# The dense mixer's gate and up product by Strassen's algorithm, with the sums of weight blocks on GpSimd

## The diff under test

Per chunk, tokens are halved (2 x 256), input features are halved (2 x 4 blocks of 128), and gate and up are the two halves of the output. The eight block products become seven (P1 to P7, Winograd's form of Strassen's algorithm), each 4 x 3 matmuls of 256 columns. Four sums of weight blocks per chunk (`tsum`) and four sums of activation blocks per block pair (`ssums`) come from GpSimd; ScalarE and VectorE split the sums into high and low parts, ScalarE copies P1, P5 and P6 from PSUM to SBUF (`passed`) and VectorE adds them to the later products. A chunk now has seven blocks of weights to split where it had four. The cast of the activations to 16 bits moves from VectorE to ScalarE. Loops over chunks are written out. The first two chunks run together, block by block, as the normed activations arrive. The eight spare matmuls ahead of each down product are gone, and P4 of a half's last chunk stands after the down product's first eight chunks.

```diff
-            with pe.Fori(0, HALVES) as e:
-                for f in range(FC):
...
-                    def gate_or_up(g, k):
-                        return product(bank[2 * (f % 2) + g][:, :], gu_hi[:, slot, g, k, :], gu_lo[:, slot, g, k, :],
-                                       hh[:, k, :], hl[:, k, :], k == 0, k == KC - 1)
...
+            def left(name, j):
+                if name in ("P1", "P2"):
+                    k = j if name == "P1" else HK + j
+                    return hh[:, k, 0:HT], hl[:, k, 0:HT]
+                if name == "P4":
+                    return hh[:, HK + j, HT:], hl[:, HK + j, HT:]
+                if name == "P3":
+                    return hh[:, j, HT:], hl[:, j, HT:]
+                n = ("P5", "P6", "P7").index(name)
+                return s_hi[:, n, j, :], s_lo[:, n, j, :]
+            def right(name, F, j):
+                if name in ("P1", "P2", "P3"):
+                    n = int(name[1]) - 1
+                    return gd_hi[:, F % GS, n, j, :], gd_lo[:, F % GS, n, j, :]
+                n = ("P5", "P6", "P7", "P4").index(name)
+                return gt_hi[:, F % 2, n, j, :], gt_lo[:, F % 2, n, j, :]
+            def part(name, F, j, first=False):
+                x, y = sum_banks(F)
+                out = {"P2": x[:, 0:HT], "P5": x[:, HT:], "P3": x[:, HT:]}.get(name, y[:, 0:HT])
+                (w_h, w_l), (a_h, a_l) = right(name, F, j), left(name, j)
+                pe.matmul(out, w_h, a_h, start=first and j == 0, stop=False, skip_group_check=True)
+                pe.matmul(out, w_h, a_l, start=False, stop=False, skip_group_check=True)
+                mm = pe.matmul(out, w_l, a_h, start=False, stop=j == HK - 1, skip_group_check=True)
+                if j == HK - 1:
+                    mm.then_inc(*signal("dense_mm", name, F))
...
+            def p1(F):
+                pe.wait_ge(*ready("gu_lo", "d", F))
+                if F >= 2:
+                    pe.wait_ge(*ready("dense_silu", F - 2, 1))
+                whole("P1", F, True)
+            def p2(F):
+                if F >= 2:
+                    pe.wait_ge(*ready("branch", F - 2, "x"))
+                whole("P2", F, True)
+            def p3(F):
+                pe.wait_ge(*ready("passed", F, "P5"))
+                whole("P3", F)
+            def p4(F):
+                pe.wait_ge(*ready("branch", F, "u3"))
+                whole("P4", F)
+            def p5(F):
+                pe.wait_ge(*ready("gu_lo", "t", F, 0))
+                whole("P5", F)
+            def p6(F):
+                pe.wait_ge(*ready("passed", F, "P1"))
+                whole("P6", F)
+            def p7(F):
+                pe.wait_ge(*ready("gu_lo", "t", F, 1))
+                pe.wait_ge(*ready("passed", F, "P6"))
+                whole("P7", F)
...
+            LATE = 3
...
+            for j in range(HK):
+                pe.wait_ge(*ready("hl", 0, "ffn", j))
+                for F in range(2):
+                    part("P1", F, j, True)
+                pe.wait_ge(*ready("hl", 0, "ffn", HK + j))
+                for F in range(2):
+                    part("P2", F, j, True)
+                if j >= 1:
+                    pe.wait_ge(*ready("hl", 0, "ffn", "s", j - 1))
+                    for F in range(2):
+                        part("P5", F, j - 1)
...
+            for F in range(2, NFF):
+                p1(F)
+                if F % FC != 0 and F > 2:
+                    p4(F - 1)
+                p2(F)
+                p5(F)
+                p6(F)
+                p3(F)
+                p7(F)
+                if F % FC == FC - 1:
+                    e = F // FC
+                    pe.wait_ge(D["y_added"], e * KC + KC - 4 + 1)
+                    down(e, 0, range(FC - LATE))
+                    p4(F)
+                    down(e, 0, range(FC - LATE, FC))
+                    for m in range(1, KC):
+                        pe.wait_ge(D["y_added"], e * KC + KC + m - 4 + 1)
+                        down(e, m, range(FC))
...
+            def gd_hi_part(F):
+                act.wait_ge(*ready(f"dw_loaded{F % WS}", F))
+                if F >= GS:
+                    act.wait_ge(*ready("dense_mm", "P3", F - GS))
+                act.activation(gd_hi_[:, F % GS, :], dw[:, F % WS, BLOCK:4 * BLOCK], ACT.Copy,
+                               scale=SW).then_inc(*signal("gu_hi", "d", F))
+            def gt_hi_part(F, h):
+                act.wait_ge(*ready("tsum", F, 2 * h + 1))
+                if F >= 2:
+                    act.wait_ge(*ready("dense_mm", ("P6", "P4")[h], F - 2))
+                act.activation(gt_hi_[:, F % 2, h * DM:(h + 1) * DM], tsum(F)[:, h * DM:(h + 1) * DM], ACT.Copy,
+                               scale=SW).then_inc(*signal("gu_hi", "t", F, h))
...
+            def pass_on(F, name):
+                x, y = sum_banks(F)
+                src, n = {"P1": (y[:, 0:HT], 0), "P6": (y[:, 0:HT], 1), "P5": (x[:, HT:], 2)}[name]
+                act.wait_ge(*ready("dense_mm", name, F))
+                if name == "P1" and F >= 2:
+                    act.wait_ge(*ready("dense_product", F - 2, "full"))
+                act.copy(passed[F % 2][:, n * HT:(n + 1) * HT], src).then_inc(*signal("passed", F, name))
+            def silu(F):
+                if F >= 2:
+                    act.wait_ge(*ready("dense_product", F - 2, "lo"))
+                act.wait_ge(*ready("branch", F, "x"))
+                act.activation(sg[:, F % 2, 0:HT], passed[F % 2][:, 0:HT], ACT.Silu,
+                               scale=1.0 / (SW * SX)).then_inc(*signal("dense_silu", F, 0))
+                act.wait_ge(*ready("dense_mm", "P4", F))
+                act.activation(sg[:, F % 2, HT:], sum_banks(F)[1][:, 0:HT], ACT.Silu,
+                               scale=1.0 / (SW * SX)).then_inc(*signal("dense_silu", F, 1))
...
+                for F in range(2, NFF):
+                    f = F % FC
+                    if f == 0:
+                        act.wait_ge(D["down_mm"], 2 * KC)
+                        for a in range(LEAD):
+                            wd_hi_part(F + a)
+                    pass_on(F, "P1")
+                    if F + 1 < NFF:
+                        gt_hi_part(F + 1, 0)
+                    if f > 0:
+                        silu(F - 1)
+                        act_hi_part(F - 1)
+                    pass_on(F, "P5")
+                    pass_on(F, "P6")
+                    if F + 1 < NFF:
+                        gt_hi_part(F + 1, 1)
+                    if F + 2 < NFF:
+                        gd_hi_part(F + 2)
+                        if f + 2 < FC:
+                            wd_hi_part(F + 2)
+                    if f == FC - 1:
+                        silu(F)
+                        act_hi_part(F)
...
+                for j in range(HK):
+                    if j >= 2:
+                        dve.wait_ge(*ready("hl", 0, "ffn", HK + j - 2))
+                        dve.wait_ge(*ready("tsum", "s", j - 2, 3))
+                    for k in (j, HK + j):
+                        dve.scalar_tensor_tensor(out=chunks[j % 2][k // HK], in0=xT[:, k, :],
+                                                 scalar=par(0, "norm_ffn", k), in1=rstd, op0=ALU.mult,
+                                                 op1=ALU.mult).then_inc(*signal("hf", 0, "ffn", k))
+                    if j >= 1:
+                        sums_lower(j - 1)
+                    for k in (j, HK + j):
+                        chunk_lower(k)
...
+            def gd_remainder(F):
+                dve.wait_ge(*ready("gu_hi", "d", F))
+                dve.scalar_tensor_tensor(out=gd_lo_[:, F % GS, :], in0=dw[:, F % WS, BLOCK:4 * BLOCK], scalar=SW,
+                                         in1=gd_hi_[:, F % GS, :], op0=ALU.mult,
+                                         op1=ALU.subtract).then_inc(*signal("gu_lo", "d", F))
+            def gt_remainder(F, h):
+                part = slice(h * DM, (h + 1) * DM)
+                dve.wait_ge(*ready("gu_hi", "t", F, h))
+                dve.scalar_tensor_tensor(out=gt_lo_[:, F % 2, part], in0=tsum(F)[:, part], scalar=SW,
+                                         in1=gt_hi_[:, F % 2, part], op0=ALU.mult,
+                                         op1=ALU.subtract).then_inc(*signal("gu_lo", "t", F, h))
...
+            def branch_x(F):
+                dve.wait_ge(*ready("dense_mm", "P3", F))
+                dve.wait_ge(*ready("passed", F, "P6"))
+                sums = passed[F % 2][:, 0:2 * HT]
+                dve.tensor_tensor(sums, sum_banks(F)[0][:, :], sums, ALU.add).then_inc(*signal("branch", F, "x"))
+            def branch_u3(F):
+                dve.wait_ge(*ready("dense_mm", "P7", F))
+                dve.wait_ge(*ready("passed", F, "P5"))
+                up = passed[F % 2][:, 2 * HT:]
+                dve.tensor_tensor(up, sum_banks(F)[1][:, 0:HT], up, ALU.add).then_inc(*signal("branch", F, "u3"))
+            def gated(F):
+                dve.wait_ge(*ready("dense_silu", F, 1))
```

(203 more changed lines are left out.)

164 lines of the change are left out of this document (73 added, 91 removed).

## The program it belongs to

```python
def rmsnorm(x, g):
    xf = x.astype(jnp.float32)
    y = xf * lax.rsqrt(jnp.mean(xf * xf, axis=-1, keepdims=True) + EPS)
    return (y * g.astype(jnp.float32)).astype(x.dtype)

def swiglu(x, wg, wu, wd):
    return (jax.nn.silu(x @ wg) * (x @ wu)) @ wd

# layer 0
x = x + mixer(h, ...)
h = rmsnorm(x, norm_ffn[0])
x = x + swiglu(h, ffn_w_gate[0], ffn_w_up[0], ffn_w_down[0])   # (1024, 2816) twice, (2816, 1024)
```

## Baseline

| | before |
|---|---|
| median of 3 runs | 1481.35 us |
| profiled execution, its own time | 1482.91 us |
| its span | 1481.1 us |
| TensorE busy | 1390.9 us (94%) |
| VectorE busy | 958.5 us (65%) |
| ScalarE busy | 699.4 us (47%) |
| GpSimd busy | 106.4 us (7%) |
| chain that ended last | TensorE 78%, VectorE 11%, ScalarE 6% |
| dense stage, 307.6 to 617 us: TensorE, VectorE, ScalarE, GpSimd busy | 308.4, 124.8, 78.9, 3.4 us |
| output projection and norm, 262 to 307 us: the same | 44.4, 23.7, 12.7, 22.3 us |

### One profiled run, no edit

The page is one execution under the profiler, slowest core; times in us unless marked ns, Lnnn a source line. Parts: engine busy times, 40 slices in busy tenths (PEclk is TensorE's granted clock), DMA queues, the critical chain, the costliest instruction groups (busy, mean ns, idle before and its releaser), DMA issues.

```text
span 1481.1 us, 27400 instructions
## 1 busy us (share of the span) xinstructions
PE 1390.9 (94%) x11570; PEld 903.7 (61%) x11570; DVE 958.5 (65%) x1571; ACT 699.4 (47%) x1080; POOL 106.4 (7%) x94
## 2 busy tenths in 40 slices
PE   5999889999999999999999899989999999999992
PEld 2346344434444444444464354479999999999982
DVE  6876787464520444138757874567667778888885
ACT  4345765243210332004347662375555666777662
POOL 0010400500000000220102002200000000000002
PEclk9999999999999999999999999999999999999997
DMA  5520780325220441015210001086678889889975
GB/s 194 192 86 29 250 296 9 129 98 187 100 85 0 170 170 71 0 61 191 86 43 29 1 1 57 1 328 224 229 260 301 287 301 339 325 320 345 345 279 186
DMA packets 36856, 244.62 MB, mean 165 GB/s; under 512 B 5192, under 2 KB 6216, under 8 KB 22272
## 3 DMA queue, kind: packets, MB, share of 16 engines
q1 hardware_dynamic: 29344, 216.59, 39.8%
q0 software_dynamic: 6816, 25.69, 5.3%
q10 hardware_dynamic: 576, 0.64, 0.1%
HBM read 214.37 MB, written 26.44 MB: 163 GB/s over the span
## 4 chain that ended last, share of the span: by engine, by line
PE 78%; DVE 11%; ACT 6%; issue 3%; DMA 2%; POOL 0%; ACTq 0%; SPq 0%; DVEq 0%; POOLq 0%
PE bank L993 18%; PE bank L995 18%; PE bank L994 18%; PE bank L1196 3%; ACT arena L698 3%; DVE arena L818 2%; PE bank L1242 2%; PE bank L591 2%; PE bank L592 2%; PE bank L590 2%; PE bank L556 2%; PE bank L1212 2%; DVE bank L1869 1%; PE bank L397 1%; DVE arena L1892 1%
## 5 line engine op out<-in xcount | busy, mean ns | idle before, releaser
L818 DVE SCALAR_TENSOR_TENSOR arena<-arena 128x3072 f16<-128x3072 f32 x86 | 288.8, 3358 | 77.4 <-ACT arena L698 77.1
L698 ACT ACTIVATE arena<-arena 128x3072 f16<-128x3072 f32 x86 | 237.0, 2756 | 0.1
L993 PE MATMUL bank<-arena 128*128 128x512 bf16 (+4 forms) x880 | 209.8, 261 | 3.8 <-DVE arena L818 1.8
L994 PE MATMUL bank<-arena 128*128 128x512 f16 (+4 forms) x880 | 209.7, 261 | 0.0
L995 PE MATMUL bank<-arena 128*128 128x512 bf16 (+4 forms) x880 | 209.7, 261 | 0.0
L590 PE MATMUL bank<-arena 128*128 128x128 bf16 (+5 forms) x704 | 139.9, 229 | 1.1 <-DVE arena L851 1.1
L592 PE MATMUL bank<-arena 128*128 128x128 bf16 (+5 forms) x704 | 139.9, 229 | 0.0
L591 PE MATMUL bank<-arena 128*128 128x128 f16 (+5 forms) x704 | 139.9, 229 | 0.0
L993 PE MATMUL bank<-wring_hi,arena 128*128 128x128 bf16 (+2 forms) x704 | 133.8, 226 | 5.8 <-DVE arena L818 4.9
L993 PE MATMUL bank<-hh,arena 128*128 128x512 bf16 x352 | 133.5, 379 | 1.2 <-DVE hl L1601 0.9
L993 PE MATMUL bank<-hh,wring_hi 128*128 128x512 bf16 x352 | 133.6, 380 | 0.8 <-DVE hl L1601 0.8
(11 more groups left out here) (294 smaller groups left out, 2589.9 us busy)
## 6 DMA issues: line engine op xcount, KB each, us to landing
arena<-in_ew SPq DMA_DIRECT2D x86, 1536.0 KB, 8.3
arena<-in_dw SPq DMA_DIRECT2D x22, 1536.0 KB, 6.5
wstage<-in_w_chunk SPq DMA_DIRECT2D x44, 512.0 KB, 3.6
expert_results<-iota POOLq DMA_DIRECT2D x9, 2048.0 KB, 21.2
arena<-in_cmp_w SPq DMA_DIRECT2D x2, 2048.0 KB, 9.2
expert_results<-wstage SPq DMA_DIRECT2D x7, 512.0 KB
arena<-in_w_tok SPq DMA_DIRECT2D x2, 1096.0 KB, 7.3
xT<-in_x SPq DMA_DIRECT2D x4, 512.0 KB, 6.8
```

Of the source, the lines that this page charges most:

```text
L698: act.activation(ew_hi_[:, G % EP, :], ew[:, G % ES, :], ACT.Copy, scale=SW).then_inc(M["hi_ready"], 1)
L818: dve.scalar_tensor_tensor(out=ew_lo_[:, G % EP, :], in0=ew[:, G % ES, :], scalar=SW, in1=ew_hi_[:, G % EP, :], op0=ALU.mult, op1=ALU.subt ...
L993: pe.matmul(out, w_hi, x_hi, start=first, stop=False)
L994: pe.matmul(out, w_hi, x_lo, start=False, stop=False)
```

## Forecast, written ahead of the run

TensorE was taken to bound the dense stage before, a resource shared by VectorE and GpSimd after: 1481 + 14 (loop) + 6 (norm) + 4 (first chunks) - 3 (ends of halves) = 1502 us, range 1484 to 1522.

## On the chip

Slower: a run takes 3.1% more time than it did.

The kernel became slower: 1526.7 us median (1524.23 to 1529.63, 4 runs) against 1481.49 us, a ratio of 1.0306, interval 1.0289 to 1.0323, so 45 us more.

A forecast was written before the change was run, and what follows sets the result against it.

The forecast's parts named there:

- A matmul of 256 columns takes 0.107 us and a chunk 9.0 us: Dense stage on TensorE: 84 matmuls of 256 columns a chunk, 9.0 us instead of 10.3, 28 us less over 22 chunks.
- VectorE's operations with two inputs in SBUF and GpSimd's exclude each other, and a chunk takes 11 us: Dense loop: 10 to 11 us of one shared resource plus hand-overs, 11 us a chunk instead of 10.3; 20 chunks, plus 14 us.
- the hand-overs: Dense loop: passing work among GpSimd, ScalarE and VectorE in order, counted on top of 10 to 11 us a chunk.
- The norm comes 6 us later: Ahead of the dense stage: GpSimd's eight weight sums wait for weights landed at 284 us and delay the norm's squares, plus 6.
- The first two chunks then cost 4 us: Start of the dense stage: the first two chunks wait for activation sums, made and split by GpSimd and VectorE, plus 4 us.
- The ends of the halves gain 3 us: Ends of the dense stage's two halves: the spare matmuls are dropped, minus 3 us.
- The faster way: Dense loop: VectorE leaves GpSimd room, 9.4 us a chunk, 18 us won against 7 lost ahead, about 1470 us; faster 0.18.

## Looking back

### Why the prediction was wrong

**The main cause.** The kernel is 45 us slower because GpSimd's weight sums share the way into SBUF with VectorE, because they stand ahead of the norm, and because chunk 2's load comes too late. A weight sum is one of the four subtractions of weight blocks a chunk that GpSimd makes; a remainder, below, is the low part of a weight that VectorE makes. With the sums of chunks 2 to 21 cut to 8 columns the kernel took 1496.6 us, 30 less, for a chunk then takes 9.1 us instead of 10.58; with those of chunks 0 and 1 cut, 1512.7, 14 less; with the down weights of chunks 0 and 1 split earlier, so that chunk 2's load is not late, 1516.8, 10 less. All three at once gave 1478.0 us, 3 under the kernel before.

**The way was right, the size was not.** 1502 us was forecast, 1484 to 1522; 1526.7 was measured.

- *A matmul of 256 columns takes 0.107 us and a chunk 9.0 us.* Right: 369 in 40 us, 0.108 each and 9.1 us a chunk, wherever the sums were cut away. The win it offers is real: with all sums cut, the eleven chunks of the second half and the first block of their down product took 110.0 us instead of 123.3.
- *VectorE's operations with two inputs in SBUF and GpSimd's exclude each other, and a chunk takes 11 us.* The mechanism was right, the term too large: 10.58 us where it was 10.27, so 20 chunks cost 6 us and not 14. VectorE loses 2.8 us a chunk to GpSimd (1.75 instead of 0.69 us for the gating product, 2.28 instead of 1.22 for a remainder), and GpSimd's sums take 1.6 to 2.8 us each instead of 1.27. The prediction added both engines' times, 6.9 + 4.2 = 11.1 us, and left out the two sums that read PSUM, rightly: they ran beside GpSimd (0.68 us, unchanged). The 11.1 is too large because an operation that has queued takes less than one alone: a remainder of 1024 columns ended 1.09 us after GpSimd's operation, not 1.22, and VectorE's six together held the way for 6.1 us of each chunk instead of 6.9. GpSimd's four held it for 4.5 (1.12 each) instead of 4.2. Together they fill the chunk without a gap, so in the steady loop the hand-overs, which the prediction counted on top, cost nothing. Six subtractions of 320 columns a chunk whose result nobody reads lengthened VectorE's operations in the same way (1.91 us instead of 1.22, 1.35 instead of 0.69), though in that kernel it was GpSimd's own queue that set the 11.27 us a chunk. The Trainium skill, "SBUF — State Buffer", section "SBUF: two separate sides", calls the shared pair of ports an exclusive lock, "not a bandwidth split", that an operation of VectorE with two SBUF inputs takes against one of GpSimd that reads SBUF; the trace agrees in both directions, with VectorE's 2.28 us for 1.22 and GpSimd's 2.78 for 1.27.
- *The norm comes 6 us later, for the eight weight sums that stand ahead of its squares.* This is the step that failed first. The first dense matmul came 19.6 us later (327.2 instead of 307.6). The order of the queue was foreseen, with the wait for the weights; the size was not. Weights at 284 us, eight sums of 1.04 us and 13 operations of the squares at 1 to 2 us each end at 305 to 318 us, 7 to 20 after the 298.5 of before: the 6 us sit at the lowest edge of the prediction's own prices. The last one ended at 316.7. From 283.1 to 317 us GpSimd was busy 32.4 of 33.9 us. Alone its 21 operations there take 25.1 us, 14 that read two tiles at 1.27 and seven squares at 1.04 (the price taken for all, which is a square's). The other 7 us fell on operations that ran beside VectorE's remainders, up to 2.8 us for one of 1.27; once VectorE was idle, behind 307.5 us, they took 1.04 and 1.26. So the exclusion, which the prediction added up for the loop, is not in its 6 us. With the weight sums of chunks 0 and 1 at 0.2 us each, the first square still waited until 283 us, the squares were still 7 us longer than alone, and the stage began at 316.7.
- *The first two chunks then cost 4 us for the sums of activations.* They cost 8.9, and for another reason, a term that the prediction didn't have. Chunks 0 and 1 took 30.6 us (327.2 to 357.8) where they took 21.7 (307.6 to 329.3), 8.1 of them TensorE idle: the load of chunk 2 waits for the low part of chunk 0's down weights, which VectorE makes only after the norm is split. Without that wait they took 22.5, 0.8 more than before. Before, the same load was covered by 20 us of matmuls (96 at 0.214); now there are 18 us of them (168 at 0.108), and they run inside the norm, as its blocks arrive, so nothing is left to cover it. Splitting those weights earlier gave 9.9 us back.
- *Nothing more is said of the first half.* From 357.8 us to the first down result it took 118.6 us instead of 102.8 from 329.3. Of these 15.8 us 5.0 are one wait of TensorE for ScalarE's copies, which was 1.2 us with the sums of chunks 2 to 21 cut to 8 columns. About 3 are the half clock of 357.7 to 363.5 us (28 matmuls at 0.21 us), about 3 the same from 378.9 to 384.2 (25 matmuls), about 3 the loop's 0.31 us a chunk. The rest was not taken apart.
- *The ends of the halves gain 3 us.* Little of it is left: the eight spare matmuls ahead of each down product are gone (8 x 0.214 = 1.7 us), but TensorE waits 1.4 us for VectorE's product of the last chunks where it waited 0.3, so some 0.6 us a half.
- *The faster way: 9.4 us a chunk, 18 us won, 7 lost ahead.* The loop came even lower, at 9.1 us, once GpSimd's sums were gone, but not with them.

The forecast 14 + 6 + 4 - 3 was 21 us. Measured were 19.6 ahead of the stage, 24.6 in its first half up to the first down result, and 1.2 in the second.

**What stays open.** Ahead of the stage, how the loss divides between the wait for the load and the squares that VectorE lengthens wasn't measured, nor why the savings overlap by 5 us (54.0 alone, 48.7 together). No form was tried that keeps the sums but takes them off the shared port.

### What to carry to other kernels

An engine at 7% is not free room: price its work against the engine that it shares a way into SBUF with, by adding both busy times of a round, and leave out the operations that read PSUM (here 11.1 us a chunk was worked out ahead and 10.58 measured). Do so in every stretch where both work, not only in the loop. Before putting work into an idle engine's queue, look at what stands behind it there: with a wait for a load ahead of a norm's squares, and more of VectorE's work beside them, the norm was 8 us late even with the sums behind that wait cut to nothing. And when TensorE's work shrinks, look for the loads that the old, longer work had covered.

### What the runs showed of the hardware

- Exclusion goes in turns: in the steady loop each waiting operation of VectorE is held up by one of GpSimd and the other way round, and no operation of either gets in twice while the other waits. The remainder of 1024 columns took 2.28 us instead of 1.22, a weight sum up to 2.78 instead of 1.27, of which 1.66 were VectorE's. Behind a wait the operation itself is a little shorter than alone: 1.09 us instead of 1.22, 1.12 instead of 1.27.
- A matmul of 256 columns goes at 0.108 us at full clock and 0.21 at half; 84 of them instead of 48 long ones a chunk show no cost per instruction in the windows (0.214 us for 512 columns).
- TensorE, idle for 8.1 us, then ran 5.7 us at a granted clock of 0.50; after 5.0 us idle it ran at half clock again (0.57 from 378.9 to 385 us).
